# Prompt attention of a decoder layer: scores of two groups at once on the two row halves of the array

## The chip, the cores and the metric

The kernel runs on one core of a Trainium2 chip. The time is the device time of one launch in microseconds (us). In what follows PE is the matrix engine (TensorE; PEld is its weight load), DVE is VectorE, ACT is ScalarE, SP is the engine that issues the DMAs. PSUM is the accumulator memory that PE writes: 128 partitions of 8 banks, each 512 f32 wide.

## The reference, cut to what matters

The program is one decoder layer for a prompt of 512 tokens and a decode batch of 8 times 4 tokens. The change touches one part, the attention of the prompt: 16 query heads of width 64 in 4 key/value groups (4 heads each), and three branches (compressed keys, all selected blocks, window), each with its own softmax. Selection takes 16 blocks and the prompt has only 8, so all its blocks are taken, and branches two and three are both plain causal attention, with different keys and values:

```python
qg = q.reshape(B, Q, A_KV_HEADS, A_GROUP, A_HEAD_DIM) * A_HEAD_DIM ** -0.5
p_c = masked_softmax(einsum('bqgrd,bjgd->bgrqj', qg, cmp_kv[:, :, 0]), cmp_end <= qpos)   # 31 keys
o_c = einsum('bgrqj,bjgd->bqgrd', p_c, cmp_kv[:, :, 1])
p_s = masked_softmax(einsum('bqgrd,bqgkld->bgrqkl', qg, sel[..., 0, :]), sel_pos <= qpos)
o_s = einsum('bgrqkl,bqgkld->bqgrd', p_s, sel[..., 1, :])
p_w = masked_softmax(einsum('bqgrd,bwgd->bgrqw', qg, win_kv[:, :, 0]), mask_w)
o_w = einsum('bgrqw,bwgd->bqgrd', p_w, win_kv[:, :, 1])
o = g[..., 0:1] * o_c + g[..., 1:2] * o_s + g[..., 2:3] * o_w
```

## The kernel before, in words

The layer is a sequence of blocks, each written out engine by engine with semaphores; between blocks the engines meet. The change is in `block_attention_prompt` (L1508 to L1666). All its operands are already in the core's memory, and its only transfers are two small tables of masks.

The outer loop runs over the four heads r of a group. In one turn of it there are 48 units: 4 groups g, 4 query tiles i of 128 tokens, 3 branches br. A unit has 31 keys (branch 0) or b = i + 1 blocks of 128 keys (branches 1 and 2). Its stages are:

- score (L1562, PE): queries of the tile as weights, keys as the moving operand, out to a score bank. The keys of two groups lie on partitions 0 to 63 and 64 to 127 of one tile, so `qs` holds the queries of r twice, once with zeros on the upper and once with zeros on the lower half, and the matmul runs over all 128 rows. A mask is added by a bf16 matmul (L1565).
- largest (L1638, DVE): the negated maximum of a row.
- exponent (L1613, ACT): exp with that bias, its row sum beside it, into `prob`.
- turn (L1584, PE): b transposes into a turning bank.
- move (L1606, ACT): copy of that bank into `pT`.
- weigh (L1576, PE): b matmuls with the values, 64 columns each, into an output bank.
- combine (L1650 to L1658, DVE): after three units (a tile), six linked instructions that weight the three branches and write the rows of `ha`.

What stands in which order is fixed by hand through lags, counted in units: in step n PE scores unit n, weighs n - 6 and turns n - 3; ACT moves n - 4 and then takes the exponent of n; DVE takes the largest of n, and after each third unit combines the tile whose last unit is n - 7. There are three score banks, three turning banks and two output banks. All engines work strictly in their written order, so an instruction that waits holds back everything behind it on its engine.

At the head of each turn ACT waits until the last unit has been weighed, copies the queries of r into `qs` (L1598, two copies of 64 partitions by 1024), and PE waits for that (L1554).

## Time and profile before

| | us |
|---|---|
| time, median of 3 runs (lowest, highest) | 2515.37 (2507.03, 2516.16) |
| the profiled execution: its own time, its span | 2519.19, 2517.3 |
| prompt attention, from about 931 us of the span to about 1195 us | 264 |
| in it: PE busy, DVE busy, ACT busy | 245, 156, 160 |

A busy PE is not a PE at its peak: instructions are pipelined, and the duration of a matmul holds some 0.2 us of filling, so what a stream costs is read from the distance of its starts. An f32 matmul leaves two records of PE, one for each part of its weights, and a transpose leaves one. The granted clock has two levels here: 1.00 is 2.4 GHz and 0.50 is 1.2 GHz.

### The profile page before, as it was taken

Reading aid. Unit: us, or ns where it says so; the run is one execution under the profiler, and the core shown is the slowest. Engines: PE = TensorE matmul, PEld = TensorE weight load, DVE = VectorE, ACT = ScalarE, POOL = GpSimd, SP = SyncE. Lnnn points to the kernel's source line nnn. Section 1 sums busy time; section 2 is a strip of 40 time slices with the busy share of each in tenths; the row PEclk is TensorE's granted clock in tenths of the full one; section 3 lists DMA queues with packets and bytes.
Section 4 is the critical chain, followed back from the end, with each engine's and each line's share of the span. In section 5 each row is a group of like instructions: output and inputs, shape, how many; then the busy total and the mean of one; then the engine's idle time right before and its main releaser. Section 6 shows DMA issues by size and latency. Waiting matters only on the chain. (4 is left out here: it accounts for less than half of the span.)

```text
span 2517.3 us, 37602 instructions
## 1 busy us (share of the span) xinstructions
PE 2179.2 (87%) x13260; PEld 1612.4 (64%) x13260; DVE 827.3 (33%) x1984; ACT 676.7 (27%) x1474; POOL 67.3 (3%) x147
## 2 busy tenths in 40 slices
PE   6999967799499889999678888878998779997996
PEld 3873335444234477777566667758997579997664
DVE  2001115422411115566133334322212454544334
ACT  1100021011100025665223333322111335553232
POOL 0000000000000000000000000000000111111001
PEclk7999987865599859999788888878999979999998
DMA  7212430142252100000465555541223213322121
GB/s 259 100 67 100 162 116 10 45 133 83 92 157 77 37 3 2 0 0 0 147 184 163 155 153 155 155 132 56 71 80 105 67 34 89 95 83 75 52 76 61
DMA packets 195931, 228.57 MB, mean 91 GB/s; under 512 B 21383, under 2 KB 142156, under 8 KB 195395
## 3 DMA queue, kind: packets, MB, share of 16 engines
q1 hardware_dynamic: 195822, 227.23, 28.7%
q8 instruction: 55, 0.90, 0.1%
q14 instruction: 54, 0.44, 0.1%
HBM read 211.66 MB, written 23.85 MB: 94 GB/s over the span
## 5 line engine op out<-in xcount | busy, mean ns | idle before, releaser
L199 PE MATMUL ps<-h_high,up_split_weights 128*128 128x272 f32 x1408 | 235.9, 290 | 6.5 <-DVE h_low L187 6.5
L199 PEld LDWEIGHTS ps<-h_high,up_split_weights 128*128 128x128 f32 x1408 | 199.7, 190 | 6.6 <-issue 6.6
L237 PE MATMUL ps<-weights,h_fm 128*128 128x512 f32 (+1 forms) x400 | 174.9, 598 | 10.1 <-DMA rope_table<-in_rope 10.1
L2211 PE MATMUL ps<-ffn_out_split_weights,ffn_out_split_lhs 128*128 128x512 f32 (+1 forms) x660 | 156.6, 400 | 5.5 <-DVE ffn_out_y L2267 5.5
L2211 PEld LDWEIGHTS ps<-ffn_out_split_weights,ffn_out_split_lhs 128*128 128x128 f32 (+1 forms) x660 | 115.9, 176 | 47.2 <-issue 7.5
L199 PE MATMUL ps<-h_low,up_split_weights 128*128 128x272 f32 x704 | 145.9, 289 | 0.0
L237 PEld LDWEIGHTS ps<-weights,h_fm 128*128 128x128 f32 (+1 forms) x400 | 69.4, 176 | 114.9 <-issue 104.6
L587 PE MATMUL ps<-weights,h_fm 128*128 128x512 f32 (+1 forms) x320 | 141.3, 596 | 0.8 <-ACT gate_rows L604 0.8
L216 PE MATMUL ps<-h_fm,weights 128*128 128x272 f32 x512 | 120.6, 400 | 1.6 <-ACTq L596 1.6
L1407 PE MATMUL ps<-dc_segments_fm,cmp_w_sb 64*128 64x128 f32 x2048 | 120.8, 274 | 0.0
L1407 PEld LDWEIGHTS ps<-dc_segments_fm,cmp_w_sb 64*128 64x128 f32 x2048 | 116.2, 188 | 4.0 <-issue 4.0
L216 PEld LDWEIGHTS ps<-h_fm,weights 128*128 128x128 f32 x512 | 99.2, 194 | 22.7 <-issue 1.7
L199 PEld LDWEIGHTS ps<-h_low,up_split_weights 128*128 128x128 f32 x704 | 111.5, 190 | 0.0
L1613 ACT ACTIVATE prob<-ps,minus_max 128x31 f32<-128x31 f32 (+2 forms) x192 | 87.2, 454 | 88.8 <-DVE minus_max L1638 82.4
L587 PEld LDWEIGHTS ps<-weights,h_fm 128*128 128x128 f32 (+1 forms) x320 | 54.5, 174 | 84.5 <-issue 81.4
L1638 DVE TENSOR_REDUCE minus_max<-ps 128x1 f32<-128x31 f32 (+2 forms) x192 | 74.5, 388 | 76.2 <-PE ps L1565 73.0
L1562 PE MATMUL ps<-kT_prompt,q_of_r 128*128 128x128 f32 (+3 forms) x256 | 97.8, 468 | 0.0
L1576 PEld LDWEIGHTS ps<-kv_prompt,prob_turned 128*128 128x128 f32 x640 | 81.7, 192 | 21.7 <-issue 9.2
L1576 PE MATMUL ps<-kv_prompt,prob_turned 128*128 128x64 f32 x640 | 91.9, 275 | 0.0
L199 PE MATMUL ps<-h_high,branches_split_weights 128*128 128x272 f32 x512 | 89.7, 295 | 0.0
L1393 PE MATMUL ps<-ident_sb,weights 128*128 128x128 f32 x512 | 65.2, 286 | 26.2 <-DMA weights<-in_cache_cmp_kv 25.5
L1909 ACT COPY k_turned<-ps 128x512 f32<-128x512 f32 x80 | 45.4, 584 | 150.2 <-PE ps L1827 150.2
(447 smaller groups left out, 3419.4 us busy)
## 6 DMA issues: line engine op xcount, KB each, us to landing
weights<-in_cache_cmp_kv SPq DMA_DIRECT2D x128, 256.0 KB, 2.9
slc_pages<-in_cache_slc_kv SPq DMA_DIRECT2D x256, 128.0 KB, 2.1
weights<-in_w_in SPq DMA_DIRECT2D x13, 2048.0 KB, 8.3
weights<-in_w_up SPq DMA_DIRECT2D x44, 512.0 KB, 4.6
ada_rest_weights<-in_w_ada SPq DMA_DIRECT2D x16, 1024.0 KB, 8.7
weights<-in_w_down SPq DMA_DIRECT2D x10, 1024.0 KB, 5.0
mlstm_fm_then_residual<-in_state_C SPq DMA_DIRECT2D x8, 1024.0 KB, 6.3
out_s_C<-c_new SPq DMA_DIRECT2D x8, 1024.0 KB, 8.4
```

What stands on the lines that cost most here:

```text
L199: last = pe.matmul(out(half), a[:, k, c0:c0 + P], b[:, k, half * HALF:(half + 1) * HALF], start=k == 0 and n == 0, stop=k == KT - 1 and n ...
L216: last = pe.matmul(ps[:, 2 * (j % 4) + half, 0:HALF], w[:, k, c0 + j * P:c0 + (j + 1) * P], rhs[:, k, half * HALF:(half + 1) * HALF], star ...
L237: last = pe.matmul(ps[0:rows(t), (at + t) % 5, 0:width], lhs[:, k, cols(t)], w[:, k, c0:c0 + width], start=k == 0, stop=k == ktiles - 1)
L587: last = pe.matmul(s.ps[0:rows(t), t, :], s.ht[:, k, cols(t)], ring.view(c % 2)[:, k, :], start=k == 0, stop=k == KT - 1)
L1393: last = pe.transpose(self.s.ps[:, self.BANKS[v % 4], P * pg:P * (pg + 1)], source(first + pg)[:, 256 * kv + P * gp:256 * kv + P * (gp + 1 ...
L1407: last = pe.matmul(out[:, :, self.wide * h:self.wide * (h + 1)], s.w1[AD * o:AD * (o + 1), kv, at].rearrange("p a e -> p (a e)"), self.xt[ ...
L1562: pe.matmul(bank[:, 0:keys(u)], qs[:, g % 2, g // 2, cols(i)], rhs, start=True, stop=False)
L1576: last = pe.matmul(s.ps[:, O_BANKS[tile % 2], AD * br:AD * (br + 1)], pT[0:w, u % 3, P * j:P * (j + 1)], v, start=j == 0, stop=j == blocks ...
L1613: act.activation(prob[:, u % 4, 0:keys(u)], s.ps[:, S_BANKS[u % 3], 0:keys(u)], ACT.Exp, bias=nmax[:, u % 8:u % 8 + 1], accum_out=sums[:, ...
L1638: last = dve.tensor_reduce(nm, s.ps[:, S_BANKS[u % 3], 0:keys(u)], X, ALU.max, negate=True)
L1909: act.copy(kT[:, (v // 2) % 2, v % 2, :], s.ps[:, 6 + v % 2, :]).then_inc(k_moved, 1)
L2211: last = pe.matmul(s.ps[0:rows(t), t, :], x[:, k, cols(t)], w[:, k, :], start=k0 + k == 0 and term == 0, stop=k0 + k == ktiles - 1 and ter ...
```

## The change

The unit of the pipeline becomes a pair of groups, (p, i, br), with 24 pairs in a turn of r; o is the group in the pair. `qs` keeps the queries of both groups one above the other, without zeros, and the scores of a pair are two matmuls of 64 rows each, one on partitions 0 to 63, one on 64 to 127, into two banks (L1562 becomes L1563). There are now 2 x 2 score banks, two turning banks (one for each o), and two output banks that hold both groups of a tile. The lags, counted in pairs, are 2 for weigh, 1 for turn and move, and 3 for combine (1 pair is 2 units). ACT takes both exponents of pair n before both moves of pair n - 1. DVE combines both groups of a tile one after the other. The copy into `qs` is one of 128 partitions, and it waits for the scores only.

```diff
-        qs = sb("q_of_r", [P, 2, 2, SEQ])
+        qs = sb("q_of_r", [P, 2, SEQ])
...
-        pT = sb("prob_turned", [P, 3, SEQ])
+        pT = sb("prob_turned", [P, 4, SEQ])
...
-        UNITS = [(g, i, br) for g in range(G) for i in range(PT_) for br in range(3)]
+        UNITS = [(p, i, br) for p in range(2) for i in range(PT_) for br in range(3)]
         N = len(UNITS)
-        S_BANKS, T_BANKS, O_BANKS = (0, 1, 2), (3, 4, 5), (6, 7)
-        TURN, MOVE, WEIGH, COMBINE = 3, 4, 6, 7
-        EXPED, TURNED, MOVED, WEIGHED, COMB = 3, 4, 3, 3, 4
...
+        TURN, WEIGH, COMBINE = 1, 2, 3
+        S_BANK = lambda n, o: 2 * (n % 2) + o
+        T_BANK = lambda o: 4 + o
+        O_BANK = lambda n: 6 + n // 3 % 2
+        EXPED, TURNED, MOVED, WEIGHED, COMB = 4, 4, 2, 4, 4
...
+            def score(r, n):
+                p, i, br = UNITS[n]
+                pe.wait_ge(exped, r * 2 * N + (2 * n - 4 + 2 + EXPED))
+                for o in range(2):
+                    h = slice(AD * o, AD * (o + 1))
+                    rhs = s.kc_p[h, p, :] if br == 0 else s.kT[h, br - 1, p, 0:keys(n)]
+                    pe.matmul(s.ps[:, S_BANK(n, o), 0:keys(n)], qs[h, p, cols(i)], rhs, start=True, stop=False)
+                for o in range(2):
+                    bank = s.ps[:, S_BANK(n, o), :]
+                    out, mask = (bank[:, 0:PCMP], cmp_add[:, i, :]) if br == 0 else (bank[:, keys(n) - P:keys(n)], causal[:])
+                    pe.matmul(out, eye[:], mask, start=False, stop=True).then_inc(scored, 1)
+            def turn(r, n):
+                for o in range(2):
+                    pe.wait_ge(exped, r * 2 * N + (2 * n + o + 1 + EXPED))
+                    pe.wait_ge(moved, r * 2 * N + (2 * n + o - 2 + 1 + MOVED))
+                    for j, w in blocks(n):
+                        last = pe.transpose(s.ps[0:w, T_BANK(o), P * j:P * (j + 1)], prob[:, 2 * (n % 2) + o, P * j:P * j + w],
+                                            s.ident[:])
+                    last.then_inc(turned, 1)
+            def weigh(r, n):
+                p, i, br = UNITS[n]
+                if br == 0:
+                    pe.wait_ge(combined, r * (2 * N // 3) + (2 * (n // 3) - 4 + 2 + COMB))
+                for o in range(2):
+                    g = 2 * p + o
+                    pe.wait_ge(moved, r * 2 * N + (2 * n + o + 1 + MOVED))
+                    for j, w in blocks(n):
+                        v = s.vc_p[:, AD * g:AD * (g + 1)] if br == 0 else \
+                            s.kv[:, j, 512 * br + 256 + AD * g:512 * br + 256 + AD * (g + 1)]
+                        last = pe.matmul(s.ps[:, O_BANK(n), AD * (3 * o + br):AD * (3 * o + br + 1)],
+                                         pT[0:w, 2 * (n % 2) + o, P * j:P * (j + 1)], v, start=j == 0, stop=j == blocks(n)[-1][0])
+                    last.then_inc(weighed, 1)
...
             with pe.Fori(0, R) as r:
                 pe.wait_ge(q_ready, r + 1)
                 for n in range(N + WEIGH):
                     if n < N:
...
+                        score(r, n)
...
+                        weigh(r, n - WEIGH)
...
+                        turn(r, n - TURN)
...
+            def exponent(r, n):
+                for o in range(2):
+                    u = 2 * n + o
+                    act.wait_ge(maxed, r * 2 * N + (u + 1))
+                    act.wait_ge(turned, r * 2 * N + (u - 4 + 1 + TURNED))
+                    if n % 3 == 0:
+                        act.wait_ge(combined, r * (2 * N // 3) + (2 * (n // 3) - 4 + 2 + COMB))
+                    act.activation(prob[:, u % 4, 0:keys(n)], s.ps[:, S_BANK(n, o), 0:keys(n)], ACT.Exp,
+                                   bias=nmax[:, u % 8:u % 8 + 1],
+                                   accum_out=sums[:, 2 * (n // 3 % 2) + o, n % 3:n % 3 + 1]).then_inc(exped, 1)
+            def move(r, n):
+                w, width = (PCMP, P) if UNITS[n][2] == 0 else (P, keys(n))
+                for o in range(2):
+                    u = 2 * n + o
+                    act.wait_ge(turned, r * 2 * N + (u + 1 + TURNED))
+                    act.wait_ge(weighed, r * 2 * N + (u - 4 + 1 + WEIGHED))
+                    act.copy(pT[0:w, u % 4, 0:width], s.ps[0:w, T_BANK(o), 0:width]).then_inc(moved, 1)
...
-                act.wait_ge(weighed, r * N + WEIGHED)
-                for odd in range(2):
-                    h = slice(AD * odd, AD * (odd + 1))
-                    last = act.copy(qs[h, odd], s.qT[h, :, bass.ds(r, 1), :].rearrange("p a o n -> p (a o) n"))
-                last.then_inc(q_ready, 1)
...
+                act.wait_ge(scored, r * 2 * N)
+                act.copy(qs[:], s.qT[:, :, bass.ds(r, 1), :].rearrange("p a o n -> p (a o) n")).then_inc(q_ready, 1)
+                for n in range(N + TURN):
...
+                        exponent(r, n)
+                    if n >= TURN:
+                        move(r, n - TURN)
...
-            dve.memset(qs[AD:P, 0], 0.0)
-            dve.memset(qs[0:AD, 1], 0.0)
...
-            STEPS = G + N // 3 * 5
+            STEPS = 4 + 2 * N // 3 * 5
...
+                    p, i, _ = UNITS[3 * t]
+                    for o in range(2):
+                        g = 2 * p + o
+                        dve.wait_ge(exped, r * 2 * N + (6 * t + 5 + o + EXPED))
+                        link(dve.tensor_scalar(alpha[:, o], sums[:, 2 * (t % 2) + o], TINY, None, ALU.max))
+                        link(dve.reciprocal(alpha[:, o], alpha[:, o]))
+                        gate = s.branch_gates[:, i, bass.ds(r * 3 + 12 * g, 3)]
+                        link(dve.tensor_tensor(alpha[:, o], alpha[:, o], gate, ALU.mult))
+                        dve.wait_ge(weighed, r * 2 * N + (6 * t + 6 + WEIGHED))
+                        out = s.ps[:, O_BANK(3 * t), 3 * AD * o:3 * AD * (o + 1)]
+                        link(dve.tensor_scalar(acc[:, o], out[:, 0:AD], alpha[:, o, 0:1], None, ALU.mult))
+                        link(dve.scalar_tensor_tensor(acc[:, o], out[:, AD:2 * AD], alpha[:, o, 1:2], acc[:, o], ALU.mult, ALU.add))
+                        dve.scalar_tensor_tensor(s.ha[:, i, bass.ds(r * AD + 256 * g, AD)], out[:, 2 * AD:3 * AD], alpha[:, o, 2:3],
+                                                 acc[:, o], ALU.mult, ALU.add).then_inc(combined, 1)
```

Where the order of instructions changes: the rows name what each writes and reads (`ps` is PSUM), the shape, and a count. The order in which PE works through two score steps with 512 keys (query tile 3), before:

```order
L1562 MATMUL ps<-kT_prompt,q_of_r 128x512
L1565 MATMUL ps<-causal_add,identity_bf 128x128
L1576 MATMUL ps<-kv_prompt,prob_turned 128x64 x2
L1584 MATMUL ps<-ident_sb,prob 128x128 x3
L1560 REGISTER_ALU
L1562 MATMUL ps<-kT_prompt,q_of_r 128x512
L1565 MATMUL ps<-causal_add,identity_bf 128x128
L1576 MATMUL ps<-kv_prompt,prob_turned 128x64 x2
L1584 MATMUL ps<-ident_sb,prob 128x128 x3
```

and after, L1563 being the scores, L1567 the masks, L1590 weigh, L1575 turn:

```order
L1563 MATMUL ps<-kT_prompt,q_of_r 128x512 x2
L1567 MATMUL ps<-causal_add,identity_bf 128x128 x2
L1590 MATMUL ps<-kv_prompt,prob_turned 128x64 x6
L1572 REGISTER_ALU
L1575 MATMUL ps<-ident_sb,prob 31x128
L1572 REGISTER_ALU
L1575 MATMUL ps<-ident_sb,prob 31x128
L1563 MATMUL ps<-kT_prompt,q_of_r 128x512 x2
L1567 MATMUL ps<-causal_add,identity_bf 128x128 x2
```

Two scores now stand next to each other, then two masks, and the weigh and turn steps belong to pairs closer behind. On DVE, around the combination of a tile, before:

```order
L1638 TENSOR_REDUCE minus_max<-ps 128x1
L1650 TENSOR_SCALAR alpha<-sums 128x3
...
L1658 SCALAR_TENSOR_TENSOR attention_tm<-ps,alpha,acc 128x64
L1637 REGISTER_ALU
L1638 TENSOR_REDUCE minus_max<-ps 128x1
```

and after (L1662 is largest, L1675 to L1683 combine):

```order
L1662 TENSOR_REDUCE minus_max<-ps 128x1
...
L1662 TENSOR_REDUCE minus_max<-ps 128x1
L1675 TENSOR_SCALAR alpha<-sums 128x3
...
L1683 SCALAR_TENSOR_TENSOR attention_tm<-ps,alpha,acc 128x64
L1675 TENSOR_SCALAR alpha<-sums 128x3
...
L1683 SCALAR_TENSOR_TENSOR attention_tm<-ps,alpha,acc 128x64
L1661 REGISTER_ALU
L1662 TENSOR_REDUCE minus_max<-ps 128x1
```

Twelve linked instructions instead of six stand between one maximum (L1662) and the next. On ACT, before, where L1606 is move and L1613 the exponent:

```order
L1613 ACTIVATE prob,sums<-ps,minus_max 128x256
L1603 REGISTER_ALU
L1606 COPY prob_turned<-ps 128x128
L1612 REGISTER_ALU
L1613 ACTIVATE prob,sums<-ps,minus_max 128x31
L1603 REGISTER_ALU
L1606 COPY prob_turned<-ps 31x128
```

and after, L1629 being move and L1618 the exponent:

```order
L1618 ACTIVATE prob,sums<-ps,minus_max 128x128 x2
L1627 REGISTER_ALU
L1629 COPY prob_turned<-ps 128x128
L1627 REGISTER_ALU
L1629 COPY prob_turned<-ps 128x128
L1617 REGISTER_ALU
L1618 ACTIVATE prob,sums<-ps,minus_max 128x31 x2
L1627 REGISTER_ALU
L1629 COPY prob_turned<-ps 128x128
L1627 REGISTER_ALU
L1629 COPY prob_turned<-ps 128x128
```

The moves of a pair with 128 keys, which stood ahead of the next exponent, now stand behind both exponents of the next pair (the one with 31 keys).

## Rows read from the trace of the kernel before

**Rows 1.** Windows: stretch, length, busy PE PEld DVE ACT POOL, granted clock, DMA.
```profile
947.50:1000.20 52.70, 52.70 (x395) 43.23 (x394) 34.72 (x136) 32.09 (x123) 0.00 (x0) 1.00 0.01 2
1000.20:1004.00 3.80, 0.25 (x3) 0.11 (x1) 0.85 (x3) 3.37 (x3) 0.00 (x0) 0.75 0.00 0
1004.00:1008.90 4.90, 4.82 (x22) 3.96 (x23) 1.55 (x6) 2.43 (x12) 0.00 (x0) 0.50 0.00 0
```

**Rows 2.** Line L1598: count, shortest/median/longest ns, first and last start.
```profile
L1598 ACT COPY q_of_r<-qT_prompt x8: 1041/1042/1045, 935.2 to 1131.6; 64x1024 f32 x8
L1598 ACT ACT_TABLE_LOAD  x4: 1283/1283/1283, 933.9 to 1129.2; - x4
```

**Rows 3.** Timeline of PE in steady work: start, length of the merged row, form, count.
```profile
956.16 0.60 PE L1562 MATMUL ps<-kT_prompt,q_of_r 128*128 128x256 f32 x2
956.60 0.22 PE L1565 MATMUL ps<-causal_add,identity_bf 128*128 128x128 bf16 x1
956.65 1.06 PE L1576 MATMUL ps<-kv_prompt,prob_turned 128*128 128x64 f32 x8
957.55 0.28 PE L1584 MATMUL ps<-ident_sb,prob 128*128 128x128 f32 x1
957.66 0.60 PE L1562 MATMUL ps<-kT_prompt,q_of_r 128*128 128x256 f32 x2
...
959.16 0.31 PE L1562 MATMUL ps<-kc_prompt,q_of_r 128*128 128x31 f32 x2
...
959.41 0.43 PE L1576 MATMUL ps<-vc_prompt,prob_turned 31*128 31x64 f32 x2
959.77 0.30 PE L1584 MATMUL ps<-ident_sb,prob 128*31 128x128 f32 x1
959.91 0.81 PE L1562 MATMUL ps<-kT_prompt,q_of_r 128*128 128x384 f32 x2
```

**Rows 4.** Timeline of PE where 64-row and 128-row matmuls meet, decode attention.
```profile
1222.17 0.49 PE L1393 MATMUL ps<-ident_sb,weights 128*128 128x128 f32 x3
1222.59 0.38 PE L1407 MATMUL ps<-dc_segments_fm,cmp_w_sb 64*128 64x128 f32 x2
...
1232.05 0.50 PE L1407 MATMUL ps<-dc_segments_fm,cmp_w_sb 64*128 64x128 f32 x6
1232.48 0.44 PE L1393 MATMUL ps<-ident_sb,weights 128*128 128x128 f32 x2
```

**Rows 5.** Costliest groups, the page: 64-row matmuls alternating between the row halves.
```profile
L1407 PE MATMUL ps<-dc_segments_fm,cmp_w_sb 64*128 64x128 f32 x2048 | 120.8, 274 | 0.0
```

**Rows 6.** Timeline of DVE: first and last instruction of one combine.
```profile
955.88 0.16 DVE L1650 TENSOR_SCALAR alpha<-sums 128x3 f32<-128x3 f32 x1
...
957.34 0.28 DVE L1658 SCALAR_TENSOR_TENSOR attention_tm<-ps,alpha,acc 128x64 f32 x1
```

**Rows 7.** Groups by form, 935 to 1195 us: busy us, mean ns, idle before.
```profile
L1638 DVE TENSOR_REDUCE minus_max<-ps 128x1 f32<-128x512 f32 x32 | 21.9, 686 | 11.4 <-PE ps L1565 11.4
L1638 DVE TENSOR_REDUCE minus_max<-ps 128x1 f32<-128x31 f32 x64 | 12.2, 190 | 39.4 <-PE ps L1565 37.9
L1613 ACT ACTIVATE prob<-ps,minus_max 128x31 f32<-128x31 f32 x64 | 19.3, 302 | 7.7 <-DVE minus_max L1642 5.3 <-DVE minus_max L1638 2.4
L1606 ACT COPY prob_turned<-ps 128x512 f32<-128x512 f32 x32 | 18.7, 585 | 3.6 <-PE ps L1584 3.6
L1606 ACT COPY prob_turned<-ps 128x128 f32<-128x128 f32 x32 | 8.3, 259 | 0.0
```

**Rows 8.** Windows elsewhere in the span, columns as in rows 1.
```profile
531.10:532.36 1.26, 0.00 (x0) 0.00 (x0) 1.22 (x7) 0.68 (x2) 0.00 (x0) 1.00 0.26 81
540.00:630.00 90.00, 86.68 (x212) 42.46 (x212) 19.94 (x50) 12.24 (x36) 0.00 (x0) 0.50 0.26 82
440.84:455.00 14.16, 10.91 (x50) 7.90 (x51) 7.34 (x25) 0.61 (x2) 0.00 (x0) 1.00 0.03 9
911.00:925.00 14.00, 14.00 (x129) 13.73 (x128) 0.69 (x1) 0.01 (x1) 0.00 (x0) 0.50 0.01 2
```

More of the change, by code:

```diff
@@ L1524, in block_attention_prompt @@
         alpha = sb("alpha", [P, 2, 3])
-        acc = sb("acc", [P, AD])
+        acc = sb("acc", [P, 2, AD])
         in_, zeroed, q_ready, scored, maxed, exped, turned, moved, weighed, step, combined = [sem(n) for n in (
@@ L1529, in block_attention_prompt, with keys, blocks @@
         block = ctx.enter_context(nc.Block())
-        UNITS = [(g, i, br) for g in range(G) for i in range(PT_) for br in range(3)]
+        UNITS = [(p, i, br) for p in range(2) for i in range(PT_) for br in range(3)]
         N = len(UNITS)
-        S_BANKS, T_BANKS, O_BANKS = (0, 1, 2), (3, 4, 5), (6, 7)
-        TURN, MOVE, WEIGH, COMBINE = 3, 4, 6, 7
-        EXPED, TURNED, MOVED, WEIGHED, COMB = 3, 4, 3, 3, 4
-        def keys(u):
-            g, i, br = UNITS[u]
+        TURN, WEIGH, COMBINE = 1, 2, 3
[3 more added lines that the diff above has]
+        EXPED, TURNED, MOVED, WEIGHED, COMB = 4, 4, 2, 4, 4
+        def keys(n):
+            p, i, br = UNITS[n]
             return PCMP if br == 0 else P * (i + 1)
-        def blocks(u):
-            g, i, br = UNITS[u]
+        def blocks(n):
+            p, i, br = UNITS[n]
             return [(0, PCMP)] if br == 0 else [(j, P) for j in range(i + 1)]
@@ L1592, in _ @@
             act.wait_ge(zeroed, 1)
-            with act.Fori(0, R) as r:
-                act.wait_ge(weighed, r * N + WEIGHED)
-                for odd in range(2):
-                    h = slice(AD * odd, AD * (odd + 1))
-                    last = act.copy(qs[h, odd], s.qT[h, :, bass.ds(r, 1), :].rearrange("p a o n -> p (a o) n"))
-                last.then_inc(q_ready, 1)
-                for n in range(N + MOVE):
-                    if n >= MOVE:
-                        u = n - MOVE
-                        act.wait_ge(turned, r * N + (u + 1 + TURNED))
-                        act.wait_ge(weighed, r * N + (u + 1))
-                        w, width = (PCMP, P) if UNITS[u][2] == 0 else (P, keys(u))
-                        act.copy(pT[0:w, u % 3, 0:width], s.ps[0:w, T_BANKS[u % 3], 0:width]).then_inc(moved, 1)
-                    if n < N:
-                        u = n
-                        act.wait_ge(maxed, r * N + (u + 1))
-                        act.wait_ge(turned, r * N + (u + 1))
-                        if u % 3 == 0:
-                            act.wait_ge(combined, r * (N // 3) + (u // 3 + 1))
-                        act.activation(prob[:, u % 4, 0:keys(u)], s.ps[:, S_BANKS[u % 3], 0:keys(u)], ACT.Exp,
-                                       bias=nmax[:, u % 8:u % 8 + 1],
-                                       accum_out=sums[:, (u // 3) % 4, u % 3:u % 3 + 1]).then_inc(exped, 1)
@@ new lines, in largest @@
+                def largest(n):
+                    p, i, br = UNITS[n]
+                    for o in range(2):
+                        u = 2 * n + o
+                        nm = nmax[:, u % 8:u % 8 + 1]
+                        dve.wait_ge(scored, r * 2 * N + (u + 1))
+                        last = dve.tensor_reduce(nm, s.ps[:, S_BANK(n, o), 0:keys(n)], X, ALU.max, negate=True)
+                        if br == 0 and i == 0:
+                            link(last)
+                            last = dve.tensor_scalar(nm, nm, 1e29, None, ALU.min)
+                        last.then_inc(maxed, 1)
@@ new lines, in combine @@
+                def combine(t):
+                    p, i, _ = UNITS[3 * t]
+                    for o in range(2):
+                        g = 2 * p + o
[10 more added lines that the diff above has]
+                                                 acc[:, o], ALU.mult, ALU.add).then_inc(combined, 1)
```

51 lines of the change are left out of this document (2 added, 49 removed).

## The prediction

> **What bounds the kernel now.** I first read the windows of the stage, to see which engine has no slack. Between two heads of the outer loop PE is busy 52.70 of 52.70 us at clock 1.00, DVE 34.7, ACT 32.1; then come 3.8 us in which PE does almost nothing, and 4.9 us of work at clock 0.50 [rows 1]. A turn of r takes (1131.6 - 935.2 - 1.04) / 3 = 65.1 us [rows 2], four take 260.4.
>
> The timeline of PE, read start to start, says what a unit costs [rows 3]. With b blocks of keys: score 0.44 us for b = 2, so 0.22b; mask 0.05; weigh eight records in 0.90 for b = 4, so 0.225b; turn 0.11b. Together 0.555b + 0.05, that is 0.60, 1.16, 1.72, 2.27 us. A unit with 31 keys: score and mask 0.25, weigh 0.36, turn 0.14, together 0.75. A turn has 16 of these and 8 of each other size: 12 + 46 = 58 us. With the pause of 3.8 and half of the 4.9 us that were run at half clock, 64.3 of the 65.1 is explained. So PE's own stream sets the pace, and DVE waits for it (37.9 us before the smallest maxima alone) [rows 7].
>
> **Part 1, scores on the row halves.** Do two 64-row matmuls really run together? Decode attention has a stream that alternates between the halves: 2048 records of 128 columns in 120.8 us, 0.059 each [rows 5]. Over all 128 rows a record of 128 columns costs 0.11 (0.44 for two of 256) [rows 3]. So yes, and a pair costs one unit's score: 0.22b saved.
>
> But the array now goes from 128 rows to 64 and back once in each pair. At the one edge three transposes 0.11 apart start at 1222.17, so the last has streamed by 1222.50; the first 64-row record stands at 1222.59, and it lasts 0.38 where its like take 0.274 [rows 4, 5]: 0.09 of waiting and some 0.11 of weight load that nothing covers, 0.20. At the other edge the last of three pairs starts at 1232.27 and has streamed by 1232.38; the transposes start at 1232.48, the first some 0.05 longer than usual (0.44 for two that are 0.11 apart): 0.15 [rows 4]. I take 0.35 a pair, from these two edges. The bounds are 0, and 0.41 with a whole weight load at both edges.
>
> The Trainium skill has this as a rule ("TensorEngine Tiling (Array Packing)", Key Properties): changing the tiling mode drains the engine. The rows agree; without the rule the sum below would save 46 us of PE's stream, with it 12.
>
> A pair on PE then costs 0.22b + 0.35 + two masks 0.10 + 0.45b + 0.22b = 0.89b + 0.45: 1.34, 2.23, 3.12, 4.01 us. A pair with 31 keys: 0.14 + 0.35 + 0.16 + 0.58 (four weigh records, the two added ones 0.11 each) + 0.28 = 1.51. A tile (three pairs) takes 4.2, 6.0, 7.8, 9.5 us for b = 1 to 4; eight tiles take 54.9 a turn. PE's stream shrinks by 3.1 a turn, 12 us in all. Without the gaps it would be 24 x 0.35 = 8.4 more a turn, 46 in all.
>
> **Part 2, the head of a turn.** One copy of 1.04 instead of two, and it follows the last move, while PE weighs the last pair (1.8 us). Beside the table load of 1.28 [rows 2] some 0.5 us of the pause of 3.8 stay; a first pair alone in the pipe costs perhaps 1 more. The two memsets go as well, once in the launch and beside the transfer of the masks, which is waited for anyway: nothing taken.
>
> **Part 3, the lags.** Here the change adds a wait. One combine takes 955.88 to 957.62, 1.74 us [rows 6]. DVE now does two in a row, 3.48, and behind them stands the maximum of the next pair (31 keys, first of its tile). ACT takes that pair's exponents before it moves the pair before, PE weighs that only when it is moved, and the next combine stands behind maxima whose scores PE issues after that weigh. This is a closed loop, once a tile:
>
> two combines 3.48; one maximum 0.19; two exponents 0.60; first move 0.15 + 0.11b; weigh 0.45b; turn of the 31-key pair 0.28; scores of the next tile's last pair 0.20 + 0.22b' + 0.15 + 0.05 and 0.17 of filling; its two maxima 2 x (0.16 + 0.13b'). (Maxima and moves by a straight line through [rows 7]; filling from the mask's 0.22 against its 0.05 [rows 3].) Sum 5.59 + 0.56b + 0.48b'.
>
> For b to b' = 1-2, 2-3, 3-4, 4-1 that is 7.1, 8.2, 9.2, 8.3 us; PE's own work is 4.2, 6.0, 7.8, 9.5. The longer of the two: 34.0 for four tiles, 68.0 a turn, less 3.5 for the first tile, which has no combine ahead, plus 1.5 at the head: 66. So at full clock the stage takes 264 instead of 260: what the halves save, the loop takes back. Before, the lags of six and seven units left room for a combine.
>
> **Part 4, the clock.** In that loop PE stands still once a tile, for 2.9, 2.2 and 1.4 us in the first three sizes. What such pauses do: PE idle for 1.26 us from 531.1, and the 90 us from 540 on are at 0.50 though PE is 96% busy; the pause of 3.8 us had brought 0.50 before it was over [rows 8, 1]. Against it: at 440.84 PE was idle for 3.25 us of a stretch that stayed at 1.00 [rows 8]. Here the pauses come every 7 to 9 us. And being busy does not bring the clock back: 14 us of 64-row matmuls from 911 on, PE busy throughout, stayed at 0.50, while the 4.9 us of scores at the head of a turn, on 128 rows, ended at 1.00 [rows 8, 1]. Half of a pair's stream is now weigh matmuls, 64 columns wide and paced by their weight loads, and the time under scores is halved.
>
> The skill's "TensorE: Matmul & The Clock Gate" (HAM oscillation) tells of bursts that start cold again after each wait. Its rule of thumb there is that only gaps longer than ours matter; by it the clock would hold and rival 1 come out. The 1.26 us pause speaks against it here.
>
> At 0.50 PE's work for a tile doubles: 8.4, 11.9, 15.5, 19.1; the loop for the first becomes 8.7. The pauses then vanish, since PE is late everywhere.
>
> **The forecast.** Half clock in the tiles of sizes 1 to 3, where the pauses lie, and full in size 4, where PE never waits and turns and long scores follow on each other: 8.7 + 11.9 + 15.5 + 9.5 = 45.6; twice that, less 3.5, plus 1.5, is 89.2 a turn, 357 in all, 96 more than 260.4. The profiled execution took 2519, so 2615; the median of the three runs lies 4 below the profiled one: 2611. I choose this as it is nearest to what the pauses say.
>
> **Rivals.**
> 1. The clock holds (as at 440.84): +4 for the loop, less 1 for the first copy: 2522 in the profile, 2518 as median, no change that a run can tell. Against it: the 1.26 us pause.
> 2. Half clock in sizes 1 and 2 alone: 39.3 for four tiles, 76.6 a turn, 306: +46, 2561 as median. For it: the pause in size 3 is about as short as the shortest that the rows show.
> 3. Half clock throughout, as in the 90 us from 540: 55.2 for four tiles, 108.4 a turn, 434: +173, 2688.
> 4. Faster: the loop does not bind, because the second combine runs in the shadow of the first (its three small instructions are not linked to the first's last one) and the order of DVE costs less than I count. Then PE's 54.9 + 1.5 a turn at full clock count, 226: -35, 2480. It decides once the loop is shorter than PE's work, for size 1 by 2.9 us of 7.1. Against it: the linked starts in [rows 6], of which no more than a few tenths could overlap.
> 5. The halves run one after the other: PE's work for a tile grows by 0.44b, the loop by 0.22b': 7.6, 8.8, 10.1, 11.3, so 73.5 a turn and +34 at full clock, 2549. [rows 5] speaks against it.
>
> **How the numbers follow.** Forecast 0.33; rival 1 0.14; rival 2 0.25; rival 3 0.13; rival 4 0.12; rival 5 0.03 (all but 1 and 4 are slower by over 0.5%). A measurement of this kernel can tell about 0.5% (12.6 us) from no change. Faster 0.12, within 0.14, slower 0.74. The range from 2514 to 2690 leaves out rival 4 and the ends of rivals 1 and 3; the bounds of the gap, 0 and 0.41 a pair, move the full-clock cases by -34 and +6 at most, where PE alone sets the pace. The forecast's own range is 2585 to 2640.
>
> **What would show it.** The scores of a pair starting together and taking 0.44 for b = 2, with gaps of 0.1 to 0.2 before and after: part 1. A pause at the head under 1.5 us: part 2. ACT's wait for the 31-key maximum behind L1683, about 3.5 us long, and PE waiting at L1590 for a move, once a tile: part 3. A granted clock of 0.50 in long stretches between the heads, where it was 1.00 [rows 1]: part 4. Clock 1.00 there and a stage near 264 us make part 4 wrong; no wait at L1590 makes part 3 wrong.

## The result, and the profile after

The changed kernel took 2626.18 us, median of four runs (2585.14 to 2656.44); the kernel before beside it 2511.20. The ratio is 1.0385, with a 95% interval from 1.022 to 1.0551. A second series (below) gave 2599.73 us and 1.0382 [1.0296, 1.0467]. A ratio leaves out, on both sides, the executions that took over 1.5% longer than the fastest of their kernel, so it is not the quotient of the medians. The kernel is slower, as forecast (2611).

The profiled execution took 2656.44 us, the longest of the eight. The stage, from the first copy of queries to the end of the last combine, is 384.6 us (946.0 to 1330.6) where it was 259.7; some 11 of the rest lie ahead of it. Line L1634 of after answers to [rows 2]:

```profile
L1634 ACT ACT_TABLE_LOAD  x4: 1283/1283/1283, 944.7 to 1229.4; - x4
L1634 ACT COPY q_of_r<-qT_prompt x4: 1045/1045/1045, 946.0 to 1230.7; 128x1024 f32 x4
```

A turn takes (1230.7 - 946.0) / 3 = 94.9 us, against 65.1. The windows of after (columns as in [rows 1]) say why: the whole stage, then a stretch of a turn with no pause, then the short stretch that follows it.

```profile
946.00:1330.60 384.60, 367.71 (x1728) 272.88 (x1728) 147.28 (x592) 164.03 (x583) 0.00 (x0) 0.55 0.00 0
985.00:1029.70 44.70, 44.70 (x198) 32.65 (x197) 16.06 (x67) 17.40 (x67) 0.00 (x0) 0.50 0.00 1
1029.70:1033.10 3.40, 2.38 (x20) 2.04 (x18) 2.80 (x10) 2.41 (x6) 0.00 (x0) 0.99 0.00 0
```

A mean clock of 0.55 in the stage means that a tenth of it ran at 1.00. PE is busy throughout the 44.70 us and stays at 0.50. Full clock comes twice a turn, for 3 to 7 us, late in a tile of size 4, and each of the eight times it is gone within some 2 us after PE has begun to stand still for 0.5 to 1.1 us (here 2.38 busy of 3.40). Before, the same place of a turn read 52.70 of 52.70 at 1.00 [rows 1].

The waits of after in the stage (us in total, times, longest) show part 3, and a pause at the heads:

```profile
DVE minus_max L1662 <- PE ps L1567: 188.1, 66, 5.0
ACT prob L1618 <- DVE minus_max L1662: 133.6, 85, 2.7
ACT prob L1618 <- DVE minus_max L1666: 21.5, 8, 4.0
PE ps L1575 <- ACT prob L1618: 6.5, 3, 2.2
PE ps L1590 <- ACT prob_turned L1629: 6.5, 8, 1.1
PE ps L1563 <- ACT q_of_r L1634: 6.2, 1, 6.2
```

ACT waits up to 4.0 us for a 31-key maximum that stands behind the combines (L1666 is a second instruction on those of the first query tile, and the longest of these waits are at the heads), and PE at L1590 for a move; but PE's waits there are 6.5 us in 385. At half clock PE is late almost everywhere, and DVE waits for it (188.1 us). For the copy at a head PE waits once, in the first turn; but at each of the three later heads it stands still for 2.2 us at L1575, after the scores of two pairs, until ACT has taken the first exponents of the turn, which stand behind the last combines of the turn before.

A pair with 512 keys in one of the stretches at full clock, from PE's timeline of after (columns as in [rows 3]):

```profile
980.39 0.38 PE L1575 MATMUL ps<-ident_sb,prob 128*31 128x128 f32 x2
980.71 1.13 PE L1563 MATMUL ps<-kT_prompt,q_of_r 64*128 64x512 f32 x4
981.77 0.28 PE L1567 MATMUL ps<-causal_add,identity_bf 128*128 128x128 bf16 x2
```

Two transposes 0.11 apart have streamed by 980.61. From there to the first mask it is 1.16 us: 0.88 (0.22 x 4) for both scores of four records, and 0.28 for the two changes of mode (the same reading in the run with the long halves, below, gives 0.27). The halves do run side by side.

### The profile page after: what moved, and what is told of

It reads as the page before. It is cut to its first block and busy times, and to the rows that moved or that the text cites. A ratio compares the mean times of both kernels' runs of the same rounds, so it can differ in the third digit from the quotient of the medians.

```text
span 2654.2 us, 37560 instructions
## 1 busy us (share of the span) xinstructions
PE 2312.5 (87%) x13260; PEld 1692.6 (64%) x13260; DVE 819.0 (31%) x1982; ACT 682.0 (26%) x1470; POOL 67.3 (3%) x147
## 5 line engine op out<-in xcount | busy, mean ns | idle before, releaser
L1590 PE MATMUL ps<-kv_prompt,prob_turned 128*128 128x64 f32 x640 | 142.2, 404 | 6.5 <-ACT prob_turned L1629 6.5
L1590 PEld LDWEIGHTS ps<-kv_prompt,prob_turned 128*128 128x128 f32 x640 | 133.7, 312 | 8.7 <-ACT prob_turned L1629 8.7
L1662 DVE TENSOR_REDUCE minus_max<-ps 128x1 f32<-128x31 f32 (+4 forms) x192 | 66.5, 385 | 188.8 <-PE ps L1567 188.1
L1618 ACT ACTIVATE prob<-ps,minus_max 128x31 f32<-128x31 f32 (+4 forms) x192 | 84.1, 443 | 155.2 <-DVE minus_max L1662 133.6
L1575 PE MATMUL ps<-ident_sb,prob 128*128 128x128 f32 (+1 forms) x384 | 95.6, 398 | 6.5 <-ACT prob L1618 6.5
L1563 PE MATMUL ps<-kT_prompt,q_of_r 64*128 64x128 f32 (+3 forms) x256 | 86.7, 774 | 0.0
```

Source lines behind the costliest of these rows:

```text
L1563: pe.matmul(s.ps[:, S_BANK(n, o), 0:keys(n)], qs[h, p, cols(i)], rhs, start=True, stop=False)
L1575: last = pe.transpose(s.ps[0:w, T_BANK(o), P * j:P * (j + 1)], prob[:, 2 * (n % 2) + o, P * j:P * j + w], s.ident[:])
L1590: last = pe.matmul(s.ps[:, O_BANK(n), AD * (3 * o + br):AD * (3 * o + br + 1)], pT[0:w, 2 * (n % 2) + o, P * j:P * (j + 1)], v, start=j == ...
L1618: act.activation(prob[:, u % 4, 0:keys(n)], s.ps[:, S_BANK(n, o), 0:keys(n)], ACT.Exp, bias=nmax[:, u % 8:u % 8 + 1], accum_out=sums[:, 2 ...
L1662: last = dve.tensor_reduce(nm, s.ps[:, S_BANK(n, o), 0:keys(n)], X, ALU.max, negate=True)
```

## The experiments

Whole times of every kernel here, the one before included, carry a difference of some 40 us from a stretch ahead of the stage (last section); the stage is therefore read by its own length too, from the first copy of queries to the end of the last combine, in one trace each. In the three kernels whose first queries DVE copies, that copy takes 1.4 us, where ACT's two take 2.1. The runs in the order of the story:

| kernel | stage us | mean clock | median us | ratio to before |
|---|---|---|---|---|
| before | 259.7 | 0.94 | 2509 to 2518 | 1 |
| changed | 384.6 | 0.55 | 2626 | 1.0385 [1.022, 1.0551] |
| changed, again | 353.6 | 0.64 | 2600 | 1.0382 [1.0296, 1.0467] |
| combine cut | 335.1 | 0.64 | 2598 | 1.0373 [1.0256, 1.049] |
| move first | 308.3 | 0.73 | 2528 | 1.0067 [1.0015, 1.0118] |
| full rows | 290.4 | 0.92 | 2544 | 1.011 [0.9986, 1.0234] |
| move first, full rows | 269.0 | 0.92 | 2532 | 1.0171 [1.0128, 1.0214] |
| halves, unpaired | 524.6 | 0.50 | 2782 | not given |
| halves twice | 312.2 | 0.90 | 2564 | 1.019 [1.0069, 1.031] |
| before, head early | 260.6 | 0.92 | 2519 | 0.9989 [0.991, 1.0067] |
| before, copies on DVE | 255.1 | 0.96 | 2518 | not given |
| long halves | 253.2 | 0.92 | 2500 | not given |
| head taken apart | 249.3 | 0.96 | 2467 | 0.989 [0.9808, 0.9972] |
| long halves and head | 254.5 | 0.92 | 2510 | 0.998 [0.9913, 1.0048] |

**The loop, opened in two ways.** Theory A is the prediction's: the pauses of the loop take the clock. Theory B: at 0.50 the stream of row halves, turns and weighs keeps it down.

```diff
-                    if n < N:
-                        exponent(r, n)
                     if n >= TURN:
                         move(r, n - TURN)
+                    if n < N:
+                        exponent(r, n)
```

> The changed kernel with ACT's loop turned round: it moves the turned probabilities of the pair before, and only then takes the exponents of the next pair. With that PE no longer waits, through ACT, for a maximum that stands behind two combines on DVE: the loop of part 3 is open. PE's work is the same, instruction by instruction. Theory A, the pauses of the loop take the clock: without them the stage runs at the full clock and takes what PE's own work takes, 54.9 us a turn and 1.5 at its head, some 226 to 265 us instead of 385, so 2470 to 2510 in all, granted clock of the stage over 0.9. Theory B, the stream itself keeps the clock down once it is at 0.50 (in the changed kernel PE is busy for 44.70 of 44.70 us from 985 on, without a pause, and stays at 0.50): the turn's head or any other pause brings it there, and it stays, so the stage takes 360 to 395 us, 2600 to 2640 in all, granted clock of the stage 0.5 to 0.6. Theory C, the order on ACT does not matter: 2626, with PE's waits for a move as they were.

```diff
-                        link(dve.tensor_scalar(alpha[:, o], sums[:, 2 * (t % 2) + o], TINY, None, ALU.max))
...
-                        dve.scalar_tensor_tensor(s.ha[:, i, bass.ds(r * AD + 256 * g, AD)], out[:, 2 * AD:3 * AD], alpha[:, o, 2:3],
-                                                 acc[:, o], ALU.mult, ALU.add).then_inc(combined, 1)
+                        dve.tensor_copy(s.ha[:, i, bass.ds(r * AD + 256 * g, AD)], out[:, 0:AD]).then_inc(combined, 1)
```

> The changed kernel with the combine cut to one copy of the first branch's output for each group: the reciprocals, the gates and the two other branches are left out, so the two combines of 3.48 us become two copies of some 0.2 us each, and the maxima behind them come 3 us earlier. PE's work is the same. Theory A, the pauses of the loop take the clock: the stage falls to some 226 to 265 us, 2470 to 2510 in all, clock over 0.9. Theory B, the stream of 64-row scores, turns and weighs stays at 0.50 whoever waits: the stage takes 350 to 390 us, 2590 to 2630 in all, clock 0.5 to 0.6. The two experiments that open the loop should agree with each other under either theory.

Neither theory's stage came (the whole time with the combine cut, 2598, lies where B had it). With the move first the stage is 308 us, 45 to 76 less than in the two traces of the changed kernel (the median of 2528 us flatters it: the traced run was short ahead of the stage, and by their times so were six of the other nine). Its windows, two parts of one turn:

```profile
1066.00:1089.00 23.00, 20.84 (x98) 14.74 (x98) 8.19 (x37) 10.16 (x42) 0.00 (x0) 0.50 0.00 0
1089.00:1137.00 48.00, 45.85 (x358) 34.93 (x356) 29.83 (x118) 31.18 (x106) 0.00 (x0) 0.99 0.00 0
```

Without the loop, full clock can hold once it is there: 358 of a turn's 432 records in 48 us, a pace of 57.9 us a turn, near the 54.9 + 1.5 that the prediction gave to PE alone. But a head that is reached at 1.00 brings 0.50 back, and at times less is enough: stretches at 1.00 in the first two turns ended at 960 and 1028 us, after PE had stood still for 0.72 us in front of the first two of these rows. In the third and fourth turn it stands still at the same place just as long (the third row; 0.73 at 1184), and the clock stays at 1.00 until the next head, or the end:

```profile
957.39 0.56 PE L1575 MATMUL ps<-ident_sb,prob 128*31 128x128 f32 x2 [0.72 <-ACT prob L1618]
...
1028.26 0.69 PE L1575 MATMUL ps<-ident_sb,prob 128*31 128x128 f32 x2 [0.72 <-ACT prob L1618]
...
1112.36 0.56 PE L1575 MATMUL ps<-ident_sb,prob 128*31 128x128 f32 x2 [0.72 <-ACT prob L1618]
```

With the combine cut the gain is smaller, 18 to 50 us of the stage, and the two do not agree as both theories asked: there ACT still takes exponents before it moves, so PE still waits at L1590. The first line is the move first, the second the combine cut:

```profile
PE ps L1590 <- ACT prob_turned L1629: 1.4, 6, 0.2
```

```profile
PE ps L1590 <- ACT prob_turned L1629: 7.9, 13, 1.1
```

So on the row halves full clock can end after a short pause, though it does not after each, and the combines are only one part of what makes the pauses.

**The pauses kept, the halves undone.**

```diff
-                    rhs = s.kc_p[h, p, :] if br == 0 else s.kT[h, br - 1, p, 0:keys(n)]
-                    pe.matmul(s.ps[:, S_BANK(n, o), 0:keys(n)], qs[h, p, cols(i)], rhs, start=True, stop=False)
+                    rhs = s.kc_p[:, p, :] if br == 0 else s.kT[:, br - 1, p, 0:keys(n)]
+                    pe.matmul(s.ps[:, S_BANK(n, o), 0:keys(n)], qs[:, o, p, cols(i)], rhs, start=True, stop=False)
```

> The changed kernel with part 1 alone undone: the queries of the two groups lie in two tensors with zeros in the other half, as before the change, and each score runs over all 128 rows, the two of a pair one after the other (0.44b us instead of 0.22b, no change of mode). Pairs, banks, lags, the loop and its combines stay. PE gets 0.44b - 0.22b - 0.35 more work a pair at the full clock, and the head one more copy of 1.04 us. Theory A, the loop's pauses set the clock: they are still there, so half clock in sizes 1 to 3, and with PE's work of 3.9, 6.1, 8.4 and 10.6 us for a tile the stage takes about 380 us, 2620 in all, no faster than the changed kernel. Theory B, it is the 64-row scores that do not bring the clock back: the 128-row ones do, after each pause, and the stage takes 290 to 310 us though PE has more to do, 2530 to 2555 in all, granted clock of the stage 0.7 to 0.85. Theory C, only work counts: slower than the changed kernel, over 2640.

2544 us, stage 290.4: theory B's number, with a clock of 0.92 that is above its 0.7 to 0.85; A and C had no gain. One turn of it, and its waits in the stage:

```profile
1026.00:1088.00 62.00, 55.62 (x393) 44.80 (x391) 33.21 (x131) 33.86 (x124) 0.00 (x0) 0.99 0.00 0
```

```profile
PE ps L1589 <- ACT prob_turned L1628: 23.2, 38, 1.7
```

PE stands still for 6.4 of 62 us, by up to 1.7 at a time, more than in the changed kernel, and the clock stays at 1.00 to the next head, in all four turns. Pauses of this length, by themselves, do not take it.

> Both edits together: scores on all 128 rows, and ACT moves before it takes exponents. What is left of the change is the pairs, the banks, the shorter lags and the later end of the head's wait. Theories A and B both expect no loop and a clock that comes back: the stage takes 255 to 275 us, as in the kernel before (about 262), 2500 to 2525 in all, clock over 0.8. If it stays near 2626, neither the loop nor the rows are the cause, and it is the shorter lags themselves. If A alone holds, the move's order alone (the other experiment) does as well as this one; if B alone holds, the full rows alone do nearly as well.

269.0 us in the stage, as expected; 2532 us in all, above the 2500 to 2525. Set against the run before, it prices the loop at full clock, in one trace each: 290.4 - 269.0 = 21.4 us, 5.3 a turn.

**Half rows, or little time under scores?** Two runs separate them. The first is the kernel before with 64-row scores and nothing else (no pair, no loop):

```diff
-                        rhs = s.kc_p[:, g // 2, :] if br == 0 else s.kT[:, br - 1, g // 2, 0:keys(u)]
-                        pe.matmul(bank[:, 0:keys(u)], qs[:, g % 2, g // 2, cols(i)], rhs, start=True, stop=False)
+                        h = slice(AD * (g % 2), AD * (g % 2 + 1))
+                        rhs = s.kc_p[h, g // 2, :] if br == 0 else s.kT[h, br - 1, g // 2, 0:keys(u)]
+                        pe.matmul(bank[:, 0:keys(u)], qs[h, g // 2, cols(i)], rhs, start=True, stop=False)
```

> The kernel before with one thing of the change: each score runs over the 64 rows of its own group (one query tensor without zeros, one copy of 1.04 us a turn instead of two), still one unit at a time, with the banks, the lags and the single combine of before. No two scores run side by side, so PE gets no shorter stream, and it changes mode once for each of the 48 units of a turn. If the granted clock holds: 48 x 0.35 = 17 us a turn, less where a weight load hides it, so the stage takes 300 to 330 us against 259.7, 2560 to 2590 in all. Theory B, after the full-row run: what takes the clock is that fewer rows work in the scores; then the clock goes here as in the changed kernel, though there is neither a pair nor a loop, and the stage takes 420 to 560 us, 2680 to 2820 in all. Theory A, the pauses at the loop take it: there are none here, so the clock holds over 0.8 of full in the stage.

```profile
931.00:1454.00 523.00, 514.37 (x1728) 337.58 (x1728) 156.56 (x589) 176.89 (x583) 0.00 (x0) 0.50 0.00 0
```

Theory B's case at its worst: PE busy for 514 of 523 us at 0.50 throughout, 2782 in all. This run also changes mode 48 times a turn, twice as often as the changed kernel, and by itself cannot tell that from the half rows.

The second is the changed kernel with each pair's scores taken twice on the halves:

```diff
-                for o in range(2):
+                for k in range(4):
+                    o = k % 2
...
-                    pe.matmul(s.ps[:, S_BANK(n, o), 0:keys(n)], qs[h, p, cols(i)], rhs, start=True, stop=False)
+                    pe.matmul(s.ps[:, S_BANK(n, o), 0:keys(n)], qs[h, p, cols(i)], rhs, start=k < 2, stop=False)
```

> The changed kernel with every pair's scores taken twice on the row halves, with half the query each time, and added up in the bank: the same scores. A pair's scores now hold PE as long as the two 128-row scores of the full-row run (0.44b), both halves working all that time; the changes of mode and the loop of the changed kernel stay. Theory B1, the clock goes where the scores' matmuls are short beside the rest of the stream: with them twice as long it comes back and holds as in the full-row run (stage 290 us), so 290 to 315 us here, 2540 to 2570 in all, faster than the changed kernel though PE does more. Theory B2, the clock goes with the half rows as such (or with the changes of mode): it stays near 0.50, the work that is added costs about 8 us a turn and tile size on top, stage 430 to 460 us, 2670 to 2710 in all. Theory C, a plain sum at whatever clock the changed kernel has: 385 and some 25 to 50 us, 2650 to 2680.

```profile
1021.00:1086.00 65.00, 60.53 (x477) 44.67 (x475) 33.89 (x135) 33.24 (x119) 0.00 (x0) 1.00 0.00 0
```

```profile
PE ps L1591 <- ACT prob_turned L1630: 12.8, 23, 1.2
```

2564 us, stage 312.2: PE has 384 more records of scores, and the stage is 41 to 72 us shorter than in the two traces of the changed kernel. The loop is there, with 12.8 us of pauses (6.5 and 11.6 in the two traces of the changed kernel), and the changes of mode are the same in number; the clock is at 1.00 for the whole stretch. That is B1. Of eight pauses of 1.1 to 1.2 us at the weigh only one (at 1154) was followed at once by 0.50; in the first trace of the changed kernel all eight, of 0.5 to 1.1, were. What separates the two kernels is how long both halves of the array work under scores. In the unpaired run the scores stream as many columns as in the kernel before, but on one half at a time, and the clock never came.

**The changed kernel again.**

> The changed kernel as it is, to set beside the runs of its parts: stage 370 to 390 us with the granted clock at 0.50 for nine tenths of it, 2600 to 2660 in all, if what its trace shows is what it always does. If its spread from 2585 to 2656 comes from the stage, then the length at 0.50 in the stage differs from run to run by tens of us, and a second trace shows longer stretches at 1.00.

Its stage was 353.6 us at a mean clock of 0.64, so the length at 0.50 does differ from one execution to the next by tens of us; the median, 2600, is at the lower end of what was expected. Full clock came for up to 20 us at a time, and PE's pauses at the weigh are longer than in the first trace:

```profile
PE ps L1590 <- ACT prob_turned L1629: 11.6, 15, 1.8
```

**Part 2 alone, on the kernel before,** and what it led to.

```diff
-                act.wait_ge(weighed, r * N + WEIGHED)
+                act.wait_ge(scored, r * N)
```

> The kernel before with part 2 alone: ACT takes the queries of the next turn as soon as the last score of the turn before has been read, instead of when its last weigh is done; all else as before. Part 2 as predicted: most of the pause of 3.8 us at each of three heads goes, and with it part of the 4.9 us at half clock that follow: 3 to 4 us a head, so the stage 259.7 becomes 246 to 252, 2503 to 2509 in all beside 2517. Rival: two copies and the table load (3.4 us) simply stand in front of the last moves of the turn, which ACT then does later, so PE waits for these instead: stage 256 to 264, no change.

No change: 0.9989 [0.991, 1.0067], the rival's number, but not by its way: PE still waits for the copies and for no move. The pause shrinks from 3.6 to 1.9 us, but the clock goes all the same, and then for longer; one head of this run:

```profile
1001.00:1003.00 2.00, 0.69 (x4) 0.69 (x5) 0.44 (x2) 1.17 (x2) 0.00 (x0) 0.73 0.00 0
1003.00:1006.00 3.00, 3.00 (x15) 2.51 (x16) 1.15 (x6) 1.73 (x9) 0.00 (x0) 0.50 0.00 0
1006.00:1012.00 6.00, 6.00 (x22) 3.87 (x21) 1.56 (x4) 2.90 (x12) 0.00 (x0) 0.50 0.00 0
```

Nine us of work at 0.50, where there were 4.9 [rows 1].

> The kernel before with the head taken off the path: DVE copies the next turn's queries right behind the last maximum of a turn (two copies, 1.0 to 1.1 us each), ACT copies none and never waits at the head. The next turn's first scores can follow the last ones while the last units of the turn are still turned and weighed. If the head's pause is the price of the copies alone, the stage falls by 3.8 us of pause and some 2.5 us at half clock at each of three heads, to 240 to 246 us, 2498 to 2504 in all. Rival: the pipe still drains at the head since its lags end with the turn, and DVE's copies hold up the last combine, which the next turn's exponents wait for: 252 to 262, no change or a few us.

2518 us, stage 255.1, in its rival's range: 4.6 us less in the trace, not to be told from no change in the whole. PE stands still for 2.6 to 2.7 us at each head, until ACT has the first exponents. After the first such pause the clock was at 0.50 from 996 to 1002 us; through the two others it stayed at 1.00, as here:

```profile
1055.94:1058.58 2.64, 0.00 (x1) 0.01 (x1) 1.00 (x5) 1.72 (x4) 0.00 (x0) 1.00 0.00 0
1058.58:1061.00 2.42, 2.42 (x19) 2.03 (x20) 1.14 (x4) 1.98 (x11) 0.00 (x0) 1.00 0.00 0
```

So on full rows, too, the same pause is followed by 0.50 at one place and not at another. DVE's copies and ACT's table load (1.28) were left in the head. The next one moves both:

```diff
+        @block.gpsimd
+        def _(pool):
+            with pool.Fori(0, R) as r:
+                pool.wait_ge(scored, (r + 1) * N)
...
+                    last = pool.tensor_copy(qs[h, odd], s.qT[h, :, bass.ds(r + 1, 1), :].rearrange("p a o n -> p (a o) n"))
+                last.then_inc(q_ready, 1)
...
-                act.wait_ge(weighed, r * N + WEIGHED)
...
+                act.activation(spare[:], s.ident[:, 0:1], ACT.Exp)
```

> An attempt at a faster kernel: the kernel before with its head taken apart. GpSimd copies the next turn's queries once the turn's last score is done, and ACT takes one exponent of a single column, read by nobody, at the start of a turn, so that its table load of 1.28 us falls in the time in which it waits for the first maxima. In the run with the copies on DVE, 2.3 to 3 us of each head were left, of which the load and the DVE copies take 1.28 and 1.4 us. So the stage falls from 252 to 243 to 249 us, with the clock at 1.00 from the second turn on, 2497 to 2512 in all beside 2515. Rival: GpSimd's copies (not in any row so far) take so long that PE waits for them, 250 to 262 us, no change.

GpSimd's copies, and a whole turn with the head that ends it, in this run:

```profile
L1619 POOL COPY q_of_r<-qT_prompt x8: 1031/1038/1042, 951.9 to 1136.8; 64x1024 f32 x8
```

```profile
1023.00:1081.00 58.00, 56.63 (x418) 46.10 (x418) 38.01 (x144) 35.99 (x138) 2.08 (x2) 0.99 0.00 0
1081.00:1088.00 7.00, 7.00 (x29) 4.72 (x28) 1.79 (x5) 3.83 (x18) 0.00 (x0) 0.55 0.00 0
```

The copies cost what they cost on ACT and nobody waits for them. The clock at 1.00 from the second turn on, which was expected, did not come: PE still stands still for 1.4 us at each head, after the first of them the clock stays, after the two others it is gone for 3 and 6 us. The stage is 249.3 us, 10.4 less than before, and the whole time is below that of the kernel before: 2467 us, 0.989 [0.981, 0.997]. Not all of the 1.1% is the head: 10.4 us are 0.4%, and five of the six runs, from 2466 to 2470, are of the kind that is short ahead of the stage (last section), one by its trace and four by their times; the sixth took 2501. Of the 67 executions of the kernel before, 13 took 2474 to 2489 us, by their times of the same kind; their median is 2482, some 15 us above that of the five.

**Halves only where they save most.**

```diff
+                    h = slice(AD * o, AD * (o + 1)) if br > 0 and i >= 2 else slice(0, P)
```

> Full rows and the move first, as in the run with both edits, but the pairs with 384 and 512 keys take their scores on the row halves, where these save most (0.22b - 0.35: 0.31 and 0.53 us a pair, 16 pairs of each in the stage, 13 us in all); pairs with fewer keys stay on all rows. If the clock holds as with both edits (0.85 of the stage at 1.00), the stage goes from 269 to 255 to 262 us, 2505 to 2530 in all. Theory B1, the clock goes where the scores' matmuls are short beside the rest of the stream: the tiles of sizes 3 and 4 now have the stream of the changed kernel, so it falls to 0.50 there at the first pause or head and comes back in sizes 1 and 2; these tiles then take twice as long for part of the time, stage 290 to 380 us, 2550 to 2640 in all.

The clock holds (0.92), against B1, which wanted it lost in sizes 3 and 4. The stage goes from 269.0 to 253.2, 15.8 less, and below the 255 to 262 expected; in the median of 2500 two of the four runs are short ahead of the stage, one by its trace and one by its time. By the pair read above, 0.44b against 0.22b + 0.28 (before the masks), 16 pairs of each size save 16 x (0.38 + 0.60) = 15.7. So part 1 is worth its price where the scores are long, and half rows in some of the pairs do not lose the clock.

> The two edits that helped, in one kernel: pairs whose long scores (384 and 512 keys) run on the row halves and the others on all rows, the move first, and the head taken apart (GpSimd copies the next turn's queries once the last score is done, ACT's table load falls at the start of a turn). In the run with the long halves PE does nothing for some 2.1 us at a head (last weigh started 1016.12, next score 1018.39), then works some 9 us at 0.50; its stage is 248 us from PE's first to its last matmul, the one with the head taken apart 247. If the copies were all that held the head, 2 us of pause and up to 4.5 us of half clock go at each of three heads: 230 to 243 us, 2480 to 2500 in all beside 2515 and less where what lies ahead of the stage is short. Rival: the two combines of 3.5 us on DVE, which stand ahead of the next turn's first maximum, hold the head anyway, PE pauses a little later and the clock falls as before: 244 to 250 us.

Stage 254.5, 2510 us, 0.998 [0.9913, 1.0048]: the rival. The head's pause stays, 2.85 us in front of the second row, for an exponent of the next turn, and ACT had waited 3.50 for that exponent's maximum, which DVE takes after the two combines:

```profile
1062.63 0.29 ACT L1619 ACTIVATE prob<-ps,minus_max 128x31 f32<-128x31 f32 x1 [3.50 <-DVE minus_max L1681]
1063.13 0.63 PE L1576 MATMUL ps<-ident_sb,prob 128*31 128x128 f32 x2 [2.85 <-ACT prob L1619]
```

## Why the prediction was right, and where it was not

**The outcome and the size.** Forecast 2611; 2626 and 2600 measured. The turn was forecast at 89.2 us and took 94.9 in the profiled execution, 88.8 in the second trace. That both medians lie within 15 us of the forecast is in part luck: the stage differs by 31 us between the two traces, and the time at 1.00 does not lie where the forecast put it, nor for its reason (part 4).

**Part 1 held.** Two halves run side by side; the changes of mode cost 0.28 a pair in the one that was read, against 0.35 with the bounds 0 and 0.41. The saving of 15.8 us by the long pairs agrees with it. Rival 5 is out.

**Part 2 did not pay.** The pause at the head was to shrink from 3.8 us to 1.5. The wait for the copy goes in the changed kernel, after the first turn, but PE stands still for 2.2 us two pairs later, for the first exponents. On the kernel before, the early copy alone gained nothing, since the clock fell after a shorter pause as well.

**Part 3 was there, and too large.** The wait of ACT behind the combines and of PE at L1590 stand in the trace, PE's 8 times for 32 tiles, only in the stretches at 1.00. The same sum with full-row scores (loop 5.24 + 0.56b + 0.70b', PE's tile 1.7 + 2.22b) gives pauses of 3.3, 2.3 and 1.4 us, 7.0 for four tiles, twice that less 3.5: 10.5 us a turn. The runs gave 5.3, and no pause over 1.7. The lags, not DVE's combine alone, close the loop: with the combine cut, PE still waited 13 times.

**Part 4, the step that failed in its cause.** "Half clock in sizes 1 to 3, where the pauses lie": half clock came, but not by the pauses alone. The full-row run waits two to 3.6 times as long at the weigh as the changed kernel (23.2 us against 11.6 and 6.5) and stays at 1.00 between its heads. The pause of 1.26 us that spoke against full clock was no measure for this stage: pauses of up to 2.64 us left the clock at 1.00 (the copies on DVE). The other half of the same paragraph carried it: being busy does not bring the clock back when the stream is turns, narrow weighs and half as much time under scores. Both are needed for what was measured: with halves in every pair and no loop, full clock lasted up to 48 us and ended at heads and, at two places of four, after pauses of 0.72; with the loop and full rows, pauses of 1.7 ended nothing. So in the first trace size 4, forecast at full clock throughout, had it for 3 to 7 us only. With a tenth of the stage at 1.00, 9.6 us a turn, the forecast's own terms give 108.4 - 9.6 = 98.8; the turn took 94.9, and 24 changes of mode at 0.28 instead of 0.35, doubled at half clock, would be 3.4 of the 3.9 between them (an estimate). In the first trace the kernel stood between the forecast and rival 3 (half clock throughout, 434 us in the stage), in the second trace just under the forecast's 357, with stretches of up to 20 us at 1.00.

**What stays open.** Why the long pairs on the halves hold the clock where all pairs on the halves do not. The order on ACT is not it, since the run with the move first has the same; what is left are the full-row scores in sizes 1 and 2 and in the 31-key pairs, and the second copy at the head, and no run took these apart. Nor is it shown why the same pause is followed by 0.50 at one place and not at another, so the pauses' share in the changed kernel stays without a number.

## What to carry to other kernels

Before shortening matmuls, look at what the granted clock stands on: in a stage at 1.00 that is filled by its longest stream, work that is taken out of PE can cost the clock of all that is left, and a kernel with more matmuls can be faster (2564 against 2600 and 2626). Use concurrent row halves only where the scores are long enough to pay for the change of mode (0.28 us here), and let whatever the next engine waits for go ahead of the new work on the queue (the move before the exponent: 45 to 76 us of the stage here, 21 where the clock held). Test a clock theory by keeping the pauses and changing the work, and the other way round; one alone would have confirmed the wrong cause. And read every pause of a trace, not only those after which the clock fell.

## What the runs showed of the hardware

A stretch ahead of the stage, which no edit touches, runs at either clock. The same window, in the kernel before and in the one with its head taken apart (the clock stands before the last two numbers):

```profile
540.00:650.00 110.00, 91.40 (x222) 43.84 (x221) 35.73 (x115) 13.84 (x39) 0.00 (x0) 0.50 0.24 77
```

```profile
540.00:650.00 110.00, 67.75 (x266) 36.59 (x265) 46.35 (x146) 19.82 (x54) 0.00 (x0) 0.74 0.34 112
```

Where the clock came back in it, the stage began at 892 to 902 us instead of 924 to 946, in three traces of fourteen. That is some 1.6% of the whole time, more than any head here is worth, and a reason to read a stage by its own length. Why it comes back in some executions and not in others was not looked into.
